# A two-layer decoder trunk: order of the experts, mixer masks in PSUM, convolution on TensorE, embedding products in the routing chain

**Profiler page.** How to read it: one execution, slowest core, us unless ns; L and a number is a source line. 1 busy time by engine, 2 the same in 40 slices (tenths; PEclk the granted TensorE clock), 3 DMA queues, 4 the chain that set the end, 5 groups by cost and what they waited for, 6 DMA issues and landing times.

```text
span 1599.6 us, 18275 instructions
## 1 busy us (share of the span) xinstructions
PE 1486.6 (93%) x6944; PEld 1087.7 (68%) x6944; DVE 932.7 (58%) x1144; ACT 792.6 (50%) x959; POOL 49.9 (3%) x59
## 2 busy tenths in 40 slices
PE   6879999999999998887899998999999999999966
PEld 6767878887788887732488734788446888886335
DVE  5786544444659877510299710898206998995005
ACT  4474444443657654410378601777105787783014
POOL 0200000000000251000000000000000000000000
PEclk7978999999989998899999999999999999999997
DMA  7322645554454521099999999999999999998981
GB/s 289 131 92 89 206 162 185 185 174 148 143 185 158 198 80 53 14 409 421 420 421 419 420 410 421 420 420 419 402 419 421 420 420 404 368 376 332 421 351 40
DMA packets 66655, 458.58 MB, mean 287 GB/s; under 512 B 9216, under 2 KB 9728, under 8 KB 11904
## 3 DMA queue, kind: packets, MB, share of 16 engines
q1 hardware_dynamic: 64592, 451.33, 71.0%
q0 software_dynamic: 1008, 4.19, 0.8%
q10 hardware_dynamic: 960, 1.82, 0.3%
HBM read 456.26 MB, written 1.05 MB: 286 GB/s over the span
## 4 chain that ended last, share of the span: by engine, by line
PE 77%; DMA 12%; DVE 5%; ACT 3%; issue 2%; SPq 0%; DVEq 0%; ACTq 0%
PE ps L1965 20%; PE ps L1967 20%; PE ps L1966 20%; PE ps L2471 7%; DMA in_xT_lo<-in_experts_dram 6%; DMA in_end<-in_experts_dram 4%; PE ps L2495 3%; DMA in_aT_lo<-in_experts_dram 2%; PE ps L2173 1%; DVE wlo L1249 1%; PE ps L1947 1%; DMA raw<-in_panels_dram 1%; PE ps L2401 0%; PE ps L2329 0%; DVE cv L1592 0%
## 5 line engine op out<-in xcount | busy, mean ns | idle before, releaser
L1249 DVE TENSOR_TENSOR wlo<-raw,whi 128x1024 fp32r<-128x1024 f32 (+2 forms) x192 | 227.6, 1205 | 177.1 <-ACT whi L699 176.1
L699 ACT ACTIVATE whi<-raw 128x1024 fp32r<-128x1024 f32 (+2 forms) x192 | 194.9, 1027 | 208.4 <-PE ps L1967 193.8
L1819 DVE TENSOR_TENSOR wlo<-raw,whi 128x1024 fp32r<-128x1024 f32 x156 | 186.1, 1223 | 18.2 <-ACT whi L1086 13.0
L1965 PE MATMUL ps<-whi,xe_hi 128*128 128x512 f32 x448 | 175.6, 392 | 3.7 <-DVE wlo L1819 3.7
L1086 ACT ACTIVATE whi<-raw 128x1024 fp32r<-128x1024 f32 x156 | 163.7, 1061 | 30.3 <-PE ps L1967 30.3
L1967 PE MATMUL ps<-whi,xe_lo 128*128 128x512 f32 x448 | 174.6, 390 | 0.0
L1966 PE MATMUL ps<-wlo,xe_hi 128*128 128x512 f32 x448 | 174.4, 389 | 0.0
L1866 DVE TENSOR_TENSOR act_e<-sg_e,ps 128x512 f32<-128x512 f32 (+1 forms) x16 | 9.9, 621 | 253.1 <-PE ps L2471 253.1
L1965 PE MATMUL ps<-whi,xT_hi 128*128 128x512 f32 (+2 forms) x352 | 142.4, 405 | 8.1 <-DVE xT_lo L1460 2.8
L1966 PE MATMUL ps<-wlo,xT_hi 128*128 128x512 f32 (+2 forms) x352 | 139.9, 397 | 0.0
L1967 PE MATMUL ps<-whi,xT_lo 128*128 128x512 f32 (+2 forms) x352 | 139.7, 397 | 0.0
(11 more groups left out here) (414 smaller groups left out, 2680.5 us busy)
## 6 DMA issues: line engine op xcount, KB each, us to landing
raw<-in_experts_dram SPq DMA_DIRECT2D x168, 1024.0 KB, 18.0
raw<-in_panels_dram SPq DMA_DIRECT2D x90, 1024.0 KB, 4.9
in_end<-in_experts_dram SPq DMA_DIRECT2D x28, 1024.0 KB, 17.9
in_xT_lo<-in_experts_dram SPq DMA_DIRECT2D x28, 1024.0 KB, 18.3
in_act<-in_experts_dram SPq DMA_DIRECT2D x28, 1024.0 KB, 18.1
hn<-in_experts_dram SPq DMA_DIRECT2D x28, 1024.0 KB, 19.9
in_pT<-in_experts_dram SPq DMA_DIRECT2D x28, 1024.0 KB, 19.5
in_aT_lo<-in_experts_dram SPq DMA_DIRECT2D x28, 1024.0 KB, 19.4
```

The costliest lines, as they stand in the source:

```text
L699: a.activation(whi[:, q % SPL, 0:n, 0:width], raw[:, ring(starts, i) % RAW, k:k + n, 0:width], ACT.Copy).then_inc(hi_done, 1)
L1249: v.tensor_tensor(wlo[:, q % SPL, 0:n, 0:width], raw[:, ring(starts, i) % RAW, k:k + n, 0:width], whi[:, q % SPL, 0:n, 0:width], ALU.subtr ...
L1819: v.tensor_tensor(wlo[:, q % SPL, :, :], panel[:, k:k + HK, :], whi[:, q % SPL, :, :], ALU.subtract).then_inc(s.lo_done, 1)
L1965: pe.matmul(out_ap, lh, rh, start=first, stop=False)
```

**Timings so far.**

- time, median of 3: 1597.07 us (1596.17 to 1599.8)
- profiled execution: 1601.4 us, span 1599.6 us
- busy in the span: PE 93%, DVE 58%, ACT 50%, POOL 3%
- transfers: 458.58 MB, mean 287 GB/s
- chain that ended last: PE 77%, DMA 12%, DVE 5%, ACT 3%, issue 2%
- 60 to 90 us (rotation of q): PE 23.18 us busy, DVE 27.06, POOL 11.41
- 107 to 127 us (end of the mixer): PE 10.95 us busy, DVE 18.54
- 683 to 703 us (first expert loads): 422 GB/s

**Computes.**

```python
def dsa_mixer(q, k, v, qi, ki, wi):                     # 64 keys of 256 per query
...
    score = einsum(wi, relu(einsum(qi, ki) * IDX_DIM ** -0.5))   # causal
    _, sel = top_k(score, n_sel)
    logits = einsum(q, k[sel]) * HEAD_DIM ** -0.5                # -inf where masked
    return einsum(softmax(logits), v[sel])

def rglru_mixer(xg, xr, conv_w, conv_b, wa, ba, wx, bx, lam):
    xc = causal_dwconv(xr, conv_w, conv_b)                       # width 4
    gate_r, gate_i = sigmoid(xc @ wa + ba), sigmoid(xc @ wx + bx)   # block diagonal
    log_a = -LRU_C * gate_r * softplus(-lam)
    b_in = sqrt(-expm1(2.0 * log_a)) * (gate_i * xc)
    return scan(exp(log_a), b_in) * gelu(xg)

def moe_swiglu(hn, router, wg, wu, wd):                 # top 2 of 8 experts, d_ff 3584
    top_val, top_idx = top_k(hn @ router, TOP_K)
    gates = sum(one_hot(top_idx, N_EXPERTS) * softmax(top_val))
    for e in range(N_EXPERTS):
        out = out + gates[..., e:e + 1] * ((silu(hn @ wg[e]) * (hn @ wu[e])) @ wd[e])
    return out

# even layer: h += [dsa | rglru](rmsnorm(h) @ w_in) @ w_out; h += swiglu; h += gated embedding
# odd layer:  h += mamba2 mixer; h += moe_swiglu; h += sigmoid(rmsnorm(h) @ gate_w) * (p @ proj)
```

**Change tried.**

- The places of the experts become large and small in turn, with a large one first; the first large one takes its tokens itself, and the ranks of the experts' gates are formed in it.
- A small expert turns its activations before the second product of the next pair, and the last but two of its downward products comes after the next expert's gather.
- The products of layer 1's embedding are cut into four parts and stand in the routing chain; the count of tokens per expert goes to PSUM ahead of the positions.
- Mixer: the convolution's GpSimd half becomes eight products with diagonal matrices on TensorE. The key mask is added in PSUM by products with `barred`; VectorE only takes the maximum from PSUM, and ScalarE takes its exponential from there. Gates and the first logits are formed in the middle of the last panel of `xg`. The output projection's first part waits for the attention.

```diff
...
-LINE = "SBSBSBBS"
+LINE = "BSBSBSBS"
...
+    barred = Place(nc, place.at + WC * 4)("barred", [P, 2, P], F32R)
...
-            pool.wait_ge(lt_sb, 2)
-            ks = slice(CONV_DVE, LRU_K)
-            shape = [P, LRU_K - CONV_DVE, SEQ]
-            for j in (3, 0, 1, 2):
-                wj = par("lru_w", a=LRU_K)[:, ks, j:j + 1].to_broadcast(shape)
-                step(pool.tensor_tensor((xc if j == 3 else gi)[:, ks, :], xrT[:, ks, j:j + SEQ], wj, ALU.mult))
-                add = gi[:, ks, :] if j != 3 else par("lru_b")[:, ks].unsqueeze(2).to_broadcast(shape)
-                ins = pool.tensor_tensor(xc[:, ks, :], xc[:, ks, :], add, ALU.add)
-                if j != 2:
-                    step(ins)
-            ins.then_inc(conv_pool, 1)
-
...
             indexed(0)
             turned(lt_ps, 0, 7, xrT[:, :, 3:3 + P], lt_sb)
+            turned(lt_ps, 1, 4, xrT[:, :, 3 + P:3 + 2 * P], lt_sb)
...
             project("q")
-            turned(lt_ps, 1, 4, xrT[:, :, 3 + P:3 + 2 * P], lt_sb)
-            turned(at_ps, 4, 5, qT[:, :, tok(0)], at_sb)
-            turned(at_ps, 5, 6, qT[:, :, tok(1)], at_sb)
+            turned(at_ps, 4, 5, qT[:, :, tok(0)], at_sb, HD ** -0.5)
+            turned(at_ps, 5, 6, qT[:, :, tok(1)], at_sb, HD ** -0.5)
+            preload(ACT.Sigmoid)
+            a.wait_ge(conv_ps, 1)
+            for k in range(CONV_DVE, LRU_K):
+                ins = a.activation(xc[:, k, :], ps[:, 7, (k - CONV_DVE) * SEQ:(k - CONV_DVE + 1) * SEQ], ACT.Identity,
+                                   bias=par("lru_b")[:, k:k + 1])
+            ins.then_inc(conv_sb, 1)
...
             project("xg")
+
             def exps(s):
                 a.wait_ge(lg_sb, s + 1)
+                if s >= 2:
+                    a.wait_ge(pt_ps, s - 1)
...
-                    ins = a.activation(probs[:, s % 2, j, 0:keys], probs[:, s % 2, j, 0:keys], ACT.Exp,
+                    src = ps[:, 4 + s, j * P:(j + 1) * P] if s < 2 else \
+                        ps[:, (6 if s == 2 else 4) + j // 2, (j % 2) * SEQ:(j % 2 + 1) * SEQ]
+                    ins = a.activation(probs[:, s % 2, j, 0:keys], src, ACT.Exp,
...
-                ins.then_inc(gate_sb, 1)
             exps(0)
             exps(1)
...
             turned_probs(0)
+            exps(2)
             turned_probs(1)
-            exps(2)
             turned_probs(2)
...
             normed(hn_hi, hn, ACT.Copy, 4).then_inc(hn_split, 1)
+            embed("o", 0)
             preload(ACT.Exp)
             a.wait_ge(lw_max, 1)
             a.activation(gw[:, 1, :], gw[:, 0, :], ACT.Exp).then_inc(lw_exp, 1)
+            embed("o", 1)
             preload(ACT.Silu)
-            embed("o", 0)
-            embed("o", 1)
...
+                if s is main and peeled:
+                    copy_tokens(s, 1)
+                    ahead(1)
+                    take_tokens_hi(s, 1)
                 ahead(SPL)
-                if s is main:
+                if s is main and peeled:
+                    pass
+                elif s is main:
...
+                for j in range(4):
+                    v.tensor_scalar(taps[:, k - CONV_DVE, j, :], ident, par("lru_w", a=LRU_K)[:, k, j:j + 1], None, ALU.mult)
+            v.tensor_scalar(barred[:, 0, :], ident, NEG, None, ALU.mult)
+            v.tensor_copy(barred[:, 1, :], cmask).then_inc(setup, 1)
             splits(ends[chunks["kv_qi"].last] + LAG)
...
@@ -1380,22 +1385,15 @@
             def kept(t):
                 keys = (t + 1) * P
-                step(v.tensor_tensor(keep[:, t, 0:keys], work[:, 0:keys], score[:, t, 0:keys], ALU.is_equal))
-                step(v.tensor_scalar(keep[:, t, 0:keys], keep[:, t, 0:keys], NEG, None, ALU.mult))
-                step(v.tensor_tensor(keep[:, t, t * P:keys], keep[:, t, t * P:keys], cmask, ALU.add))
+                v.tensor_tensor(keep[:, t, 0:keys], work[:, 0:keys], score[:, t, 0:keys], ALU.is_equal).then_inc(roped, 1)
             def masked(s):
-                t, keys = s // 2, (s // 2 + 1) * P
+                t = s // 2
                 v.wait_ge(lg_ps, s + 1)
-                if s >= 2:
-                    v.wait_ge(pt_ps, s - 1)
-                src = (ps[:, 6, :], ps[:, 7, :], ps[:, 0:2, :], ps[:, 6:8, :])[s]
+                src = (ps[:, 4, :], ps[:, 5, :], ps[:, 6:8, :], ps[:, 4:6, :])[s]
                 src = src.rearrange("p (h k) -> p h k", h=4) if t == 0 else src.rearrange("p b (h k) -> p (b h) k", h=2)
-                dst = probs[:, s % 2, :, 0:keys]
-                step(v.scalar_tensor_tensor(dst, src, HD ** -0.5, keep[:, t, 0:keys].unsqueeze(1).to_broadcast([P, 4, keys]),
-                                            ALU.mult, ALU.add))
-                v.tensor_reduce(nmax[:, s, :], dst, AX, ALU.max, negate=True).then_inc(lg_sb, 1)
+                v.tensor_reduce(nmax[:, s, :], src, AX, ALU.max, negate=True).then_inc(lg_sb, 1)
             def attended(t):
...
             kept(0)
-            splits(ends[chunks["q"].last] + 3)
...
@@ -1431,22 +1429,20 @@
                     step(ins)
             ins.then_inc(conv_done, 1)
             scores(1)
-            best(1, range(rounds // 2))
+            best(1, range(rounds))
+            kept(1)
             masked(0)
             masked(1)
-            best(1, range(rounds // 2, rounds))
-            kept(1)
+            splits(ends[chunks["xg"].last] + LAG)
+            v.wait_ge(gate_sb, 2)
+            step(v.tensor_tensor(gi[:, :, :], gi[:, :, :], xc[:, :, :], ALU.mult))
             masked(2)
-            splits(ends[chunks["xg"].last] + SPL)
-            masked(3)
-
-
             v.wait_ge(lru_a, 2)
-            v.wait_ge(gate_ps, 2)
             aa = xrT[:, :, 0:SEQ]
             step(v.tensor_tensor(aa, la[:, :, :], la[:, :, :], ALU.mult))
             v.scalar_tensor_tensor(gr[:, :, :], aa, 1.0, gr[:, :, :], ALU.add, ALU.mult).then_inc(lru_b1, 1)
-            step(v.tensor_tensor(gi[:, :, :], gi[:, :, :], xc[:, :, :], ALU.mult))
+            masked(3)
+            splits(ends[chunks["xg"].last] + SPL)
             v.wait_ge(lru_bs, 1)
             step(v.tensor_tensor(gi[:, :, :], gi[:, :, :], gr[:, :, :], ALU.mult))
             for k in range(LRU_K):
...
+            attended(0)
+            attended(1)
             v.wait_ge(lru_y, 1)
-            attended(0)
             v.wait_ge(lru_hi, 1)
             v.tensor_tensor(xT_lo[:, 4:8, :], la[:, :, :], xT_hi[:, 4:8, :], ALU.subtract).then_inc(lru_lo, 1)
-
-            attended(1)
             splits(ends[chunks["xg"].last] + SPL + 2)
             for t in range(NT):
...
-
+
+            def hn_low(t):
+
+                return v.scalar_tensor_tensor(hn_lo[:, t, :], hn[:, t, :], stat[:, 2, t:t + 1], hn_hi[:, t, :], ALU.mult,
+                                              ALU.subtract)
+
+            v.wait_ge(hn_split, 1)
+            hn_low(0)
             v.wait_ge(slot_ps, 1)
             v.wait_ge(routed_sb, 1)
             pos = ps[:, 5, 0:NT * NE].rearrange("p (t e) -> p t e", t=NT)
-            step(v.scalar_tensor_tensor(load[:, 1, :], ps[:, 5, NT * NE:(NT + 1) * NE], float(NE), order, ALU.mult, ALU.add))
+            step(v.scalar_tensor_tensor(load[:, 1, :], ps[:, 7, 0:NE], float(NE), order, ALU.mult, ALU.add))
             step(v.max(ranked[:, :], load[:, 1, :]))
             v.max_index(ids[:, :], ranked[:, :], load[:, 1, :]).then_inc(ids_set, 1)
+            step(v.tensor_tensor(gw[:, 0, :], lmax[:, :, 1], lmax[:, :, 0], ALU.subtract))
+            v.tensor_tensor(gw[:, 0, :], gw[:, 0, :], stat[:, 2, :], ALU.mult).then_inc(lw_max, 1)
+            v.wait_ge(slot_ps, 2)
             step(v.tensor_tensor(is_rank[:, :, :], load[:, 1, :].unsqueeze(1).to_broadcast([P, NE, NE]),
                                  ranked[:, :].unsqueeze(2).to_broadcast([P, NE, NE]), ALU.is_equal))
             step(v.scalar_tensor_tensor(slot[:, 0, :, 0:NE], pos, -NONE - 1.0, routed[:, :, :], ALU.add, ALU.mult))
-            v.tensor_copy(load[:, 0, :], ps[:, 5, NT * NE:(NT + 1) * NE]).then_inc(counted, 1)
+            v.tensor_copy(load[:, 0, :], ps[:, 7, 0:NE]).then_inc(counted, 1)
             step(v.tensor_scalar(slot[:, 0, :, 0:NE], slot[:, 0, :, 0:NE], NONE, None, ALU.add))
...
             ranks_of(slot_of[:, 0, :, 0:NE], slot[:, 0, :, 0:NE])
-            few = slot_of[:, 0, :, LARGE:NE]
-            step(v.tensor_scalar(by_rank[:, :, 0, 0:PAIRED], few, SLOTS - 0.5, 10 * NONE, ALU.is_ge, ALU.mult))
-            step(v.tensor_tensor(few, few, by_rank[:, :, 0, 0:PAIRED], ALU.add))
-            step(v.tensor_scalar(slot_of[:, 1, :, :], slot_of[:, 0, :, :], float(SLOTS), None, ALU.add))
             def rank():
+                few = slot_of[:, 0, :, LARGE:NE]
+                step(v.tensor_scalar(by_rank[:, :, 0, 0:PAIRED], few, SLOTS - 0.5, 10 * NONE, ALU.is_ge, ALU.mult))
+                step(v.tensor_tensor(few, few, by_rank[:, :, 0, 0:PAIRED], ALU.add))
```

(147 more changed lines are left out.)

20 lines of the change are left out of this document (3 added, 17 removed).

**After the run.** Run time went down by 0.74%.

| | before | after |
|---|---|---|
| time, median | 1596.62 us | 1587.35 us |
| profiled execution, span | 1599.6 us | 1585.4 us |
| ratio of the times | | 0.9926 (0.9914 to 0.9939) |
| the same again, on another chip | 1598.41 us | 1582.25 us, 0.9907 (0.9888 to 0.9926) |

The kernel became faster, by 0.7 to 0.9%, or 12 to 15 us, against 26 forecast. The predicted 1571 us and the range up to 1584 were missed by the first measurement; the second, 1582.25 us, lies inside the range, but beside a kernel before of 1598.41 us its ratio makes that a gain of 15 us and not of 26. Executions of one kernel differ by up to 9 us, so the ratios are used, and times inside one execution are taken from its own trace.

What follows compares the result with a forecast made beforehand. The prediction took the weights' DMA to pace the experts and TensorE's waits for VectorE to bound the mixer of layer 0. It summed 1597 - 19 (experts) - 7 (mixer) = 1571 us, range 1560 to 1584.

Steps and rivals of the forecast that it cites:

- 19 us for the order: Experts: large and small in turn recover 7.9 MB missing from DMA at 420 GB/s; the twelve slots absorb 123 against 105 us.
- DMA starts, 336 panels at 420 GB/s, end: Experts, check by the ends: transfers last from about 683 to 1545.3 us, while 336 panels at 420 GB/s need 839 us.
- 2 to 4 us kept for small stalls: Experts: 2 to 4 us of small stalls stay in the new order, leaving 19 us less.
- 7 us for the mixer: Mixer of layer 0: about 5 us from q's rotation and 4 from mask passes, 2 come back: 7 us less.
- the rotation of q: Mixer: TensorE waited 6.1 us for it; without GpSimd's convolution and with one split fewer ahead, about 5 us go.
- the mask passes: Mixer: passes of 1.2 us leave VectorE, which bounds the stretch behind; about 4 us go there.
- 2 to pay back: Mixer: 2 us come back for convolution and mask products on TensorE and the wait for attention before the output projection.
- The routing, given as 0: Before the expert ids: counting first saves about 1 us, but embedding products stand ahead and VectorE gets one more operation: 0.
- Small experts' earlier turn, given as 0: Small experts: turning the activations earlier is hidden under DMA, so 0 us.

**Why the prediction had the direction right and the size wrong.**

**What made the kernel faster.** The order of the experts, in the main. Before, two large experts stood side by side; each keeps TensorE busy for 123 us while its weights need 105 us at 420 GB/s, so the ring of 12 panels stayed full and DMA fell to 371 GB/s. With large and small in turn that dip is gone. With the old order alone put back the kernel took 1594.48 us, a ratio of 0.9972 to the kernel before, against 0.9926 and 0.9907 for the changed kernel: the order is worth 7 to 11 us of the 12 to 15 (5 to 14 with the intervals). The forecast named this cause.

**The step that failed: 19 us for the order, with a first large expert of 123 us.** The forecast took the whole dip as gained: the first large expert was to need 123 us against 105 of transfers, and the twelve places were to take up that difference. The dip was sized well: with the old order back it was 17.7 us. The time of the first large expert was not. From its first product to the small expert's first, TensorE took 129.6 us, and 123.6 us in the second large expert (us, PE, PEld, DVE, ACT, POOL busy, PEclk, DMA share, GB/s):
```profile
675.00:686.06 11.06, 5.66 (x31) 4.15 (x31) 6.11 (x18) 7.21 (x10) 0.00 (x0) 0.94 0.74 284
686.06:815.65 129.59, 126.15 (x552) 102.94 (x554) 110.94 (x121) 93.68 (x99) 0.00 (x0) 0.97 0.99 409
815.65:902.89 87.24, 81.85 (x412) 32.49 (x411) 9.18 (x12) 9.92 (x15) 0.00 (x0) 1.00 0.97 402
902.89:1026.45 123.56, 123.56 (x560) 101.40 (x562) 109.78 (x104) 94.40 (x100) 0.00 (x0) 1.00 1.01 420
```
With the old order put back, where the ranks of the gates are formed in the small expert in front, the first large one took 123.6 us as well. Two things lengthen it in the changed kernel. VectorE forms those ranks in it, and the split of the next half panel stands behind them, so TensorE waits 3.4 us for that split (start us, us, what):
```profile
703.27 0.30 DVE by_rank L1729
...
706.46 1.15 DVE wlo L1822
707.65 0.50 PE ps L1969
```
And 21 of its products, at 686 to 692 and 709 to 712 us, come every 0.43 instead of every 0.23 us, at the lower of TensorE's two clock levels (granted clock 0.97 over the expert, 1.00 in the second): about 4 us. Against these the second large expert has eight products more, which put back the result of the small one before it, 1.8 us.

The ring had room for 123.6 us and not for 129.6. Both experts start alike: 284 GB/s for 11.06 us are 3.1 MB, three panels, moved ahead of the first product of the first; and by the second's first product 3.1 + 53.0 + 35.1 = 91.2 MB have been moved (the first three rows), again 3.1 MB more than the 84 panels of 1.049 MB (88.1 MB) that stand before it. At the end of either one no transfer is issued for about 6 us, until the small expert gives its first places back (813.4 to 819.4 and 1024.2 to 1030.2 us). Behind the second this costs little (416 GB/s over the small expert, 0.6 us); behind the first, DMA lost 7.4 us between 800 and 830 us. With 42 products of 0.227 us taken out of the first large expert, which then took 119.6 us, the gap vanished and the kernel took 1577.12 us (0.9865), 7 to 10 us less; with the same products taken out of the second it took 1585.83 us (0.992), within the changed kernel's own intervals. The dip of 17.7 less the gap of 7.4 us is 10.3, within the 7 to 11 measured. Neither the forming of the ranks nor the lower clock level was taken away by itself, so how much of the 7.4 us each one costs is not shown.

So the sum "DMA starts, 336 panels at 420 GB/s, end" failed in its first 168 us, where TensorE sets the pace up to 854.50 us. A longer lead of the transfers does not help there, but fills the ring sooner: in an execution with the count of tokens moved ahead of the embedding products the ids came 13.7 instead of 10.0 us ahead of TensorE's first expert product, the gap grew from 7.4 to 10.2 us, and nothing was gained (0.9911 against 0.9907). The 2 to 4 us kept for small stalls were about right: the three later small experts ran at 416, 414 and 414 GB/s, 2.3 us in all.

**The second step: 7 us for the mixer.** 4.0 us were there at its end: the last operation of the mixer started at 121.66 us instead of 125.62. The forecast had about 5 us from the rotation of q, 4 from the mask passes and 2 to pay back. The 5 us were there for TensorE and then lost. Without GpSimd's convolution the rotation was done sooner, TensorE's wait of 6.1 us for it fell to none, and the products of the recurrence's gates started at 84.27 instead of 91.38 us. But the first products on attention probabilities started at 101.87 us, and at 101.01 before: in between the chain is ScalarE's, which does gates, roundings and exponentials in turn. From the kernel after:
```profile
84.27 3.47 PE ps L2078 x16
...
94.09 2.84 ACT whi L684 x3
...
101.87 1.11 PE ps L2124 x4
...
110.78 1.93 ACT probs L820 x8
```
The gain came behind that, and it is the one of the mask passes: before, they and four splits stood on the chain there (two passes at 105.54 and 112.55 us, splits from 107.93 for 4.62 us), and ScalarE's last exponentials started at 114.98 us; after, VectorE is not on the chain from 101.87 to 115.11 us, and they started at 110.78, 4.2 us sooner. There VectorE now stands idle for ScalarE too:
```profile
DVE gi L1447 <- ACT gr L850: 6.5, 1, 6.5
```
One cost was left out of the sum. The diagonal matrices and the mask tiles are built by VectorE at the very start, 1.8 us ahead of a split for which TensorE then waits:
```profile
27.37 1.56 DVE taps L1329 x8
...
29.20 1.14 DVE wlo L1249
```
The index products, at 60.13 us before, came at 62.44, 2.3 us later. Moving the building of the matrices to an idle place was not tried.

How much of the 4 us reaches the end is not settled by the times: with the whole old mixer put back the ratio was 0.9927, against 0.9926 and 0.9907. The traces show that they reach the routing: the addition ahead of it starts at 657.94 to 661.01 us in six profiled executions with the new mixer and at 662.88 and 664.86 us in two with the old one.

**The routing, given as 0,** was not tested by itself. From the addition ahead of it to the expert ids it took 13.5 us before, and 15.0 and 12.2 us in two profiled executions of the changed kernel, so a term of 1 us cannot be told from the spread. What the forecast did not say is that with a large expert in front the end follows TensorE's first expert product, 10 us behind the ids, and not the first transfer. **Small experts' earlier turn, given as 0,** was not tested by itself either; all but the order together gave 4.5 us (with the order put back, 0.9972 of the time before), and the mixer alone had gained 4.0 us at its end.

**What to carry to other kernels.**

Before saying that a buffer takes up the difference between a fast stream and a slower consumer, take the consumer's time at the place where it will stand. Here the large expert that was moved to the front took 129.6 us and not the 123.6 of the others, because it had work of another kind put into it and started at the lower clock level, and the ring had no room for 6 us more. A sum by bandwidth holds only from where the chain is DMA's; look where in the new order the consumer is first. Where two engines feed a serial stretch, work taken off one gives only as much as the other's own chain lies below it.

**What the runs showed of the hardware.**

VectorE's operations on 64 elements a partition took 1004 to 1170 ns in three of six groups while GpSimd worked on SBUF, and 211 to 214 ns in the others; without GpSimd's work all took 218 to 224 ns. With the old mixer put back they took 1002 to 1168 and 210 to 212 ns again. The two halves of GpSimd's convolution, 1041 to 1932 ns an operation, were not on the chain themselves; they cost TensorE the wait of 6.1 us for the rotation of q. The Trainium skill, page "SBUF — State Buffer", section "SBUF: two separate sides", has the port pair of the two engines as "an **exclusive lock**, not a bandwidth split", which VectorE operations with two SBUF inputs need beside a GpSimd operation that reads SBUF; the trace agrees, as the slow ones took 0.8 to 1.0 us longer, somewhat less than one GpSimd operation (1041 ns and more).

TensorE's granted clock around the routing differed between executions of one kernel: in the embedding products there a product of 512 columns came every 0.43 us from 664.3 to 674.6 us in one profiled execution of the changed kernel, and only from 665.4 to 668.7 us in the other, with 0.23 us before and behind (the levels of 1.2 and 2.4 GHz). The time from the addition ahead of the routing to the first expert product was 25.05 us in the one and 22.24 in the other. Since TensorE paces the first large expert, these 2.8 us are kept: from that product to the point where DMA joins the chain both took 168.4 us. To the last addition they took 853.6 and 854.8 us, so that 1.6 of the 2.8 us were left there. The Trainium skill, page "TensorE: Matmul & The Clock Gate", section "Wait — 56ns, not 53.3ns?", gives N/1.2 GHz from start to start at the lower level, which is 427 ns for 512 columns; the trace agrees with 0.43 us.
